# Product-key queries one head at a time, a reordered norm, and the forget product moved into the first norm, in an eight-core streaming encoder step

### What is the reference?

```python
sh1, sc1, g1, sh2, sc2, g2 = split(silu(c) @ w_ada + b_ada)      # adaLN
xm = rmsnorm(x, norm_mix) * (1 + sc1) + sh1
h = xm @ w_in            # q, k, v of two mixers, 8 forget columns, gates
logf = log_sigmoid(ff + b_forget)                                # 8 heads
merged = sigmoid(ga) * (ya @ w_branch_fox) + sigmoid(gb) * (yb @ w_branch_band)
x = x + g1 * (merged @ w_out)
xf = rmsnorm(x, norm_ffn) * (1 + sc2) + sh2
q = (xf @ w_query).reshape(-1, 8, 2, 128)                        # 8 heads, 2 halves
s = einsum('thcd,hcnd->thcn', q, sub_keys)                       # 128 keys a half
# top 16 of each half, top 16 of their 256 sums, softmax, expert numbers e
h = gelu(einsum('thkd,td->thk', expert_u[e], xf))
x = x + g2 * einsum('thk,thkd->td', g * h, expert_v[e]);  y = rmsnorm(x, norm_final)
```

### What was edited?

**First part.** The later adaLN blocks put chunk 4 and those behind it one stripe further (chunk 4 to stripe 1, chunk 7 to stripe 0), so that the bias matmul, still in stripe 0, and the matmul behind it stand in different stripes. The forget product is no longer a step of two split tiles: behind part (j, 0) a step "forget_parts" multiplies the four chunks of `value` of norm j in plain fp32 with 32 stationary columns, chunk i in stripe i, both halves of the tokens into banks 6 and 7, which add up over the four norms. DVE copies the sums out once, and the step "forget" adds the four stripes by two fp32 matmuls with a constant `add_heads`. w_forget is loaded whole (256 KB) into `prob` on ACT's queue with the constants. New waits: ACT before it writes `value` again, the first wide product for DVE's copy, POOL before it clears `q_pad`.

**Third part.** The first branch's products go to banks 4 to 7 with no slot to wait for; half of the merged rows' transposes stands ahead of the last branch product; w_out starts when the first half is turned. DVE forms x_own * gain and gain itself inside the w_out loop, so that one operation for each 512 columns is left behind the root. The queries run by single heads of 256 columns (w_query stored in tiles of four chunks), in banks 6 and 7; the transposes and key products of a head stand inside the product of the next. Retrieval is cut into `search` by heads and `choose` by pairs of heads.

```diff
             chunk = i * KPT + kk
-            q = chunk % 4
+            q = (chunk + (n >= ADA_FIRST and chunk >= 4)) % 4
             mm = pe.matmul(bank[q * QUAD:(q + 1) * QUAD, :], self.cond_act[:, chunk, :], w[:, kk * WIDE:(kk + 1) * WIDE],
                            start=(chunk < 4), stop=(chunk >= DC - 4), skip_group_check=True)
...
     for i in range(tiles):
+        if second_half and i == tiles // 2:
+            pe.wait_ge(*second_half)
...
-    ws.c.full_at.append((ws.whole_used, ws.used_whole))
+    return ws.whole_used, ws.used_whole
...
             steps.append(("part", *parts.pop(0)))
+            if steps[-1][2] == 0:
+                steps.append(("forget_parts", steps[-1][1]))
     steps += [("part", *parts.pop(0)), ("ada_turn", ADA_FIRST - 1), ("norm", NBLK - 1), ("part", *parts.pop(0))]
...
         steps.append(("part", NBLK - 1, u))
         if u % 2:
             stores.append(("kv_store", u // 2))
+        if u == 0:
+            steps.append(("forget_parts", NBLK - 1))
         some_wide(4)
         some_ada(3)
...
-    return {"forget": 2, "kv": 2, "ada": 1, "wide": 1, "part": 1}.get(
+    return {"kv": 2, "ada": 1, "wide": 1, "part": 1}.get(
...
+        w_forget = prob[:].rearrange("p (k h) -> p k h", h=QUAD)
+        f_part = s_prob[:, 0:T]
+        forget_in, forget_parts, forget_read = c.sem("forget_in"), c.sem("forget_parts"), c.sem("forget_read")
...
+                    elif name == "forget_parts":
+                        j = step[1]
+                        pe.wait_ge(affine, (j + 1) * CHUNKS)
+                        pe.wait_ge(forget_in, 16)
+                        for h in range(2):
+                            for i in range(CHUNKS):
+                                mm = pe.matmul(c.bank(6 + h)[i * QUAD:(i + 1) * QUAD, 0:HALF], w_forget[:, j * CHUNKS + i, :],
+                                               value[:, i, h * HALF:(h + 1) * HALF], start=(j == 0), stop=(j == NBLK - 1),
+                                               skip_group_check=True)
+                        mm.then_inc(forget_parts, 1)
                     elif name == "forget":
-                        narrow_product(ws, pe, c.take_slot(pe), xm_hi, xm_lo)
+                        slot = c.take_slot(pe)
+                        pe.wait_ge(forget_read, 1)
+                        for h in range(2):
+                            mm = pe.matmul(slot[h][0:H, 0:HALF], k["add_heads"][:], f_part[:, h * HALF:(h + 1) * HALF],
+                                           start=True, stop=True)
+                        mm.then_inc(c.out_ready, 1)
+                        c.count_fill()
...
                         if i == 0 and b:
                             pe.wait_ge(wide_read, b)
+                        elif i == 0:
+                            pe.wait_ge(forget_read, 1)
                         wide_tile(ws, pe, c.bank(7)[0:OWN, :], own(xm_hi), own(xm_lo), i, WIDE_TILES)
...
                     act.dma_start(k[name][:], inp[name]).then_inc(later_in, 16)
+                act.dma_start(w_forget, inp["w_forget"]).then_inc(forget_in, 16)
                 act.dma_start(past_rows[:, 0:PAST], inp["cache_logf"]).then_inc(past_in, 16)
...
                             act.wait_ge(normed_ready, i + 1)
                             if i >= 4:
                                 act.wait_ge(*lo_done[i - 4])
+                                act.wait_ge(forget_parts, i // CHUNKS)
...
+                    elif name == "forget_parts" and step[1] == NBLK - 1:
+                        dve.wait_ge(forget_parts, NBLK)
+                        for h in range(2):
+                            op = dve.tensor_copy(f_part[:, h * HALF:(h + 1) * HALF], c.bank(6 + h)[:, 0:HALF])
+                        op.then_inc(forget_read, 1)
```

PE's code of the third part, without the lines that it replaces:

```diff
+                def turn_half(src, half):
+                    slot = c.take_slot(pe)
+                    for i in range(8):
+                        mm = pe.transpose(slot[i // 4][:, (i % 4) * OWN:(i % 4 + 1) * OWN],
+                                          src[:, (half * 8 + i) * P:(half * 8 + i + 1) * P], k["ident"][0:OWN, 0:OWN])
+                    mm.then_inc(c.out_ready, 1)
+                    c.count_fill()
+                    return c.filled
+                for g in range(NBLK):
+                    fox_full.append(whole_product(ws, pe, c.bank(NBLK + g)[0:OWN, :], lambda i: y_t[:, 0, i, :], H // KPT))
+                ready = []
+                for g in range(NBLK):
                     a, _ = c.take_slot(pe)
+                    c.full_at.append(whole_product(ws, pe, a[0:OWN, :], lambda i: y_t[:, 1, i, :], H // KPT))
+                    ready.append(c.filled)
+                    if g == 2:
+                        pe.wait_ge(c.out_read, ready[1])
+                        halves = [turn_half(merged, 0)]
+                pe.wait_ge(c.out_read, ready[3])
+                halves.append(turn_half(merged, 1))
                 for n in range(NBLK):
                     a, _ = c.take_slot(pe)
+                    if n == 0:
+                        pe.wait_ge(c.out_read, halves[0])
+                    c.full_at.append(whole_product(ws, pe, a[0:OWN, :], lambda i: mixed[:, i, :], WIDE_TILES,
+                                                   (c.out_read, halves[1]) if n == 0 else None))
+                for half in range(2):
+                    pe.wait_ge(sem["modulated"], (half + 1) * NBLK // 2)
+                    halves[half] = turn_half(x_norm, half)
                 pe.wait_ge(keys_in, 16)
+                def query_turn(m):
                     a, _ = c.take_slot(pe)
+                    pe.wait_ge(query_in, m + 1)
+                    for i in range(2):
+                        mm = pe.transpose(a[:, i * OWN:(i + 1) * OWN], q_rows[:, m % 2, i * P:(i + 1) * P], k["ident"][0:OWN, 0:OWN])
                     mm.then_inc(c.out_ready, 1)
                     c.count_fill()
+                def query_scores(m):
+                    turned = c.filled
                     a, _ = c.take_slot(pe)
+                    pe.wait_ge(c.out_read, turned)
+                    for i in range(2):
+                        mm = pe.matmul(a[0:OWN, i * P:(i + 1) * P], q_t[:, m % 2, i, :], keys[:, 2 * m + i, :], start=True, stop=True)
                     mm.then_inc(c.out_ready, 1)
                     c.count_fill()
+                for m in range(H):
+                    if m >= 2:
+                        pe.wait_ge(query_in, m - 1)
+                    for i in range(HEAD_TILES):
+                        if m == 0 and i in (0, HEAD_TILES // 2):
+                            pe.wait_ge(c.out_read, halves[2 * i // HEAD_TILES])
+                        w = ws.next_whole(pe)
+                        for kk in range(TILE // HEAD):
+                            chunk = i * (TILE // HEAD) + kk
+                            mm = pe.matmul(c.bank(6 + m % 2)[0:OWN, 0:HEAD], mixed[:, chunk, :], w[:, kk * HEAD:(kk + 1) * HEAD],
+                                           start=(chunk == 0), stop=(chunk == DC - 1))
+                        mm.then_inc(ws.whole_used, 1)
+                        if m and i == 0:
+                            query_turn(m - 1)
+                        if m and i == 2:
+                            query_scores(m - 1)
+                    query_full.append((ws.whole_used, ws.used_whole))
+                query_turn(H - 1)
+                query_scores(H - 1)
```

DVE's code of the norm, of the choice among the sums, and its loop over heads:

```diff
+                    if n == 0:
+                        dve.scalar_tensor_tensor(out=gain, in0=ada_rows[:, scale_at], scalar=1.0, in1=gain,
+                                                 op0=ALU.add, op1=ALU.mult).then_inc(sem["scaled"], 1)
+                        dve.wait_ge(sem["scaled"], NBLK + 1)
+                    dve.wait_ge(sem["x2"], n + 1)
+                    dve.tensor_tensor(x_norm[:, at], x_own[:, at], gain[:, at], ALU.mult).then_inc(sem["raised"], 1)
                 dve.wait_ge(sem["squares"], NBLK)
...
-                for first in range(0, NBLK, 2):
-                    blocks = [slice(n * WIDE, (n + 1) * WIDE) for n in (first, first + 1)]
-                    for at in blocks:
-                        dve.scalar_tensor_tensor(out=x_norm[:, at], in0=x_own[:, at], scalar=col[:, 2:3], in1=gain[:, at],
-                                                 op0=ALU.mult, op1=ALU.mult).then_inc(sem["xn"], 1)
-                    for j, at in enumerate(blocks):
-                        dve.wait_ge(sem["xn"], 2 + first + j + 1)
-                        dve.tensor_tensor(x_norm[:, at], x_norm[:, at], ada_rows[:, D + at.start:D + at.stop],
-                                          ALU.add).then_inc(sem["modulated"], 1)
-                keep_turned()
+                dve.wait_ge(sem["raised"], NBLK)
+                for n in range(NBLK):
+                    at = slice(n * WIDE, (n + 1) * WIDE)
+                    dve.scalar_tensor_tensor(out=x_norm[:, at], in0=x_norm[:, at], scalar=col[:, 2:3], in1=ada_rows[:, D + at.start:D + at.stop],
```

(27 more changed lines are left out.)

163 lines of the change are left out of this document (68 added, 95 removed).

### Where does the old version spend its time?

The page is one execution under the profiler, slowest core; times in us unless marked ns, Lnnn a source line. Parts: engine busy times, 40 slices in busy tenths (PEclk is TensorE's granted clock), DMA queues, the critical chain, the costliest instruction groups (busy, mean ns, idle before and its releaser), DMA issues. The chain is left out here.

```text
span 1594.4 us, 16696 instructions; the slowest of 8 cores (1561.1 to 1594.4 us)
## 1 busy us (share of the span) xinstructions
PE 1407.2 (88%) x6988; PEld 828.2 (52%) x6988; DVE 572.4 (36%) x933; ACT 267.6 (17%) x356; POOL 326.6 (20%) x242
## 2 busy tenths in 40 slices
PE   6799899999999989999978987986666667999997
PEld 4378755678777757688733332324444442222221
DVE  2344543233223323232342203686777773000002
ACT  2122323222222211222222000111111110000000
POOL 0234120212222212222201000003223332333230
PEclk9899988789999989999989998999999999999999
DMA  9998687567778765866679997779999999999995
GB/s 294 330 296 291 213 254 224 189 198 233 242 246 243 237 222 190 265 219 204 195 260 308 315 304 241 257 257 319 345 335 340 335 343 339 337 345 336 340 338 196
DMA packets 103003, 437.41 MB, mean 274 GB/s; under 512 B 15768, under 2 KB 16032, under 8 KB 81440
## 3 DMA queue, kind: packets, MB, share of 16 engines
q1 hardware_dynamic: 71424, 260.41, 51.3%
q0 software_dynamic: 23040, 167.78, 30.7%
q10 hardware_dynamic: 8464, 8.15, 1.7%
HBM read 430.72 MB, written 5.57 MB: 274 GB/s over the span
## 5 line engine op out<-in xcount | busy, mean ns | idle before, releaser
L181 POOL TENSOR_TENSOR weight_lo<-weight_raw,weight_hi 128x1024 fp32r<-128x1024 f32 x66 | 158.9, 2416 | 531.2 <-ACT weight_hi L170 531.2
L170 ACT ACTIVATE weight_hi<-weight_raw 128x1024 fp32r<-128x1024 f32 x162 | 171.5, 1059 | 541.9 <-PE psum L320 238.1
L1180 PE MATMUL psum<-expert_rows,group_weights 128*32 128x512 f32 x640 | 244.9, 600 | 6.0 <-DVE group_weights L1389 5.2
L1378 DVE CUSTOM_DVE_ANT_0 expert_rows<-expert_rows,psum 128x2048 f32<-128x2048 f32 x80 | 183.0, 2288 | 68.5 <-DMA expert_rows<-in_expert_u,expert_index 68.4
L1170 PE MATMUL psum<-token_hi,pick_token 128*128 128x512 f32 x320 | 134.2, 419 | 80.0 <-DVE hidden L1378 79.2
L181 DVE TENSOR_TENSOR weight_lo<-weight_raw,weight_hi 128x1024 fp32r<-128x1024 f32 x96 | 121.6, 1270 | 145.2 <-ACT weight_hi L170 145.0
L320 PE MATMUL psum<-xm_hi,weight_hi 128*128 128x264 f32 x800 | 169.8, 295 | 2.4 <-DVE value_or_pad L1004 1.2
L320 PE MATMUL psum<-xm_lo,weight_hi 128*128 128x264 f32 x800 | 167.2, 291 | 0.0
L320 PE MATMUL psum<-xm_hi,weight_lo 128*128 128x264 f32 x800 | 167.1, 291 | 0.0
L1180 PEld LDWEIGHTS psum<-expert_rows,group_weights 128*32 128x32 f32 x640 | 63.3, 110 | 187.1 <-issue 150.1
L1430 POOL DMA_INDIRECT expert_rows<-in_expert_u,expert_index x80 | 75.0, 938 | 380.3 <-DVE expert_index L1364 216.5
(11 more groups left out here) (230 smaller groups left out, 1337.7 us busy)
## 6 DMA issues: line engine op xcount, KB each, us to landing
weight_raw<-in_w_ada SPq DMA_DIRECT2D x192, 512.0 KB, 8.3
weight_raw<-in_w_wide SPq DMA_DIRECT2D x96, 512.0 KB, 7.8
weight_raw<-in_w_kv SPq DMA_DIRECT2D x48, 512.0 KB, 7.0
weight_raw<-in_w_branch SPq DMA_DIRECT2D x32, 512.0 KB, 5.8
weight_raw<-in_w_out SPq DMA_DIRECT2D x32, 512.0 KB, 8.9
weight_raw<-in_w_peer_query SPq DMA_DIRECT2D x32, 512.0 KB, 5.0
weight_raw<-in_w_kv_first SPq DMA_DIRECT2D x16, 512.0 KB, 9.0
x_features<-in_x_features SPq DMA_DIRECT2D x4, 1056.0 KB, 12.3
```

The source lines that it names most:

```text
L170: act.activation(self.hi[j % SPLIT][:], self.raw[:, n % RAW], ACT.Copy).then_inc(self.rounded, 1)
L181: eng.tensor_tensor(self.lo[j % SPLIT][:], self.raw[:, n % RAW], self.hi[j % SPLIT][:].bitcast(F32), ALU.subtract).then_inc(self.divided[w ...
L1180: mm = pe.matmul(c.bank(n)[g * QUAD:(g + 1) * QUAD, :], wide_w[:, t, :], rows[:, i % RING, n * WIDE:(n + 1) * WIDE], start=(t < GROUPS), s ...
L1378: dve.tensor_tensor_reduce(out=rows[:, t % RING, :], in0=rows[:, t % RING, :], in1=c.bank(4 * (t % 2), 4), scale=1.0, scalar=0.0, op0=ALU. ...
```

### How long did it take before?

| what | us |
|---|---|
| median of 3 runs (1598.13 to 1617.46) | 1598.31 |
| the profiled execution's own time | 1596.21 |
| its span on the slowest core (core 2) | 1594.4 |
| spans of the other cores | 1561.1 to 1591.1 |

### What was predicted before the run?

PE was taken as the limit from 60 us, DMA at both ends, both from 856 to 977, waits from 989 to 1060. Terms -6.3 - 9.0 = -15.3 gave execution 1580.9, time 1583 us; eight-in-ten range 1568 to 1593.

### Did it help?

Faster: a run takes 1.0% less time than it did.

| | us |
|---|---|
| the change, median of 4 runs (1579.28 to 1586.3) | 1584.21 |
| the kernel before, median of 4 runs (1598.13 to 1617.46) | 1600.32 |
| ratio, 95% interval | 0.9899 (0.9871 to 0.9926) |

That is 1.0% faster, 16 us, which counts as no change by the 2% that a measurement of this kernel can tell. It lies 1.2 us from the predicted 1583. Its two parts were forecast as -6.3 (first part) and -9.0 (third part), and those have to be looked at apart.

What follows compares the result with a forecast made beforehand.

Steps and rivals of the forecast that it cites:

- First part, -6.3: First stage: forget product taken out and replaced by fp32 stripes, net -6.3 us, bounds -9 and -3.5.
- PE is the limit there, so all of it counts: Forget product on PE, 238.2 to 251.5 us: taking it out gains its whole duration, -13.2 us.
- 4.0 + 0.9: Ahead of the first wide product: four forget_parts steps add 4.0 us, its wait for DVE's copy 0.9.
- Bias, 0: Bias matmul in the adaLN blocks: moving its neighbour to another stripe changes nothing, 0 us.
- Rival (a): Adaln blocks: the bias does overlap its neighbours, 15 us less, 1568 us; chance 10%.
- Third part, -9.0: Third stage: branch and out products, norm and queries together save 9.0 us.
- Branch and out: Branch and out products: DMA is full, so PE's saved wait gives only -0.4 us, bounds +1 and -4.
- The norm: From 977.55 us to the first query product: fewer DVE operations behind the root, -4.8 us.
- Queries: Query products by single heads: 64.9 us with the slow start instead of 68.7, -3.8 us.
- rival (b): Third stage: its gain is eaten by DVE or DMA, giving 1587 to 1589 us; chance 17%.
- Rival (c): Queries: weight loads come into the open, 39 us if none overlapped, 1622 us; chance 3%.
- Rival (d): Forget_parts or first wide product: a wait moves to the next norm or DVE, 1590 at 7 us; chance 1%.

Runs made afterwards that it cites:

- e10: The kernel before with 14 of 16 chunks of the forget product left out (84 of its 96 matmuls) and nothing put in their place; ratio 0.9946.
- e4: The changed kernel with the bias matmul given 128 rows instead of 16, the added ones zero, in the same stripe; ratio 0.9895.
- e8: The changed kernel without the two multiplications of each choice, so wrong experts are gathered; last key product to numbers' transpose 17.7 us, as in the change.
- e9: The changed kernel with 20 useless matmuls ahead of each of two waits for DVE, before the second query turn and the forget turn; ratio 0.9889.

### Why the prediction came out where it did, step by step

**First part, -6.3; shown: 0 to -2.7.** The step that failed is "PE is the limit there, so all of it counts". The product took 11.9 us on undisturbed cores (13.2 only at the granted clock of 0.81), and e10 shows that of 10.3 us taken out 5.6 arrive. I had read the stretch 180 to 320 by its share, 132.6 of 140, and not the waits inside it: two waits for DVE of 2.7 and 1.5 us stood just around the product. In the change, from the first wide to the first key and value product, 5.3 us arrive (103.4 to 98.1). Waits took 2.1 (idle 8.0 to 10.1). The larger share is the clock, which no term of the sum held: low clock went from 2.6 to 12.5 us, at 0.47 us each 4.6.

The terms beside it held, though 4.3 us were added ahead of the first wide product and 1.0 at the start, which is what used up the rest: A is 281.5 before and 281.0 to 281.8 after. forget_parts: 1.10 us each (16 records from 182.28 to 183.38). Part to wide went from 112.2 to 116.5, +4.3 against 4.0 + 0.9, since the wait of the first wide product for DVE's copy (0.9, L295 <- L941 above, as laid out) lies in it. w_forget at the start: part (0, 0) at 67.3 in the mean of kernels that load it against 66.3 without, +1.0 against +0.8. The last sum, +1.2, cost nothing, since it runs beside adaLN calls in other stripes.

**Bias, 0: so it was.** The reason given, its 16 rows, is borne out by e4. The page cited there, the Trainium skill's "TensorEngine Tiling (Array Packing)", Key Properties, says that a change of tiling mode drains the engine. The traces agree, with 0.52 us from record to record on both sides of the 16 rows and 0.01 us behind the bias with 128 (e4); that it is a drain that takes this time, and not another effect of few rows, no run separates. Rival (a) was wrong for this change; where e4 makes it true, it brings 8 of the 15 us that it was priced at.

**Third part, -9.0; shown: -9.5 (C, four kernels against nine; -7.3 in the two traces compared first).** Branch and out: from 123.7 to 124.2 us to the last w_out matmul, over the undisturbed cores of those kernels, so +0.5 with a scatter of 1, against -0.4. That DMA sets it fits the gain of nothing and the 19 us old tile, but no run tried it. The norm: 11.90 to 7.12, -4.8 as laid out. Queries: 68.7 to 63.3, -5.4 against -3.8; the mis-sized term is above all the head, 7.48 instead of 7.67, since transposes and key products cost PE 0.56 a head rather than 0.77. The slow start was put at 2.5 us where the earlier trace rows give 15.79 - 13.75 = 2.04. Behind them 0.5 us are given back. A search took 5.54 instead of 5.25 and two heads with their choice 15.82 instead of 15.5, and 5.5 was what I had named as a sign of being wrong. Yet rival (b), DVE eating the gain, did not happen: on core 6 DVE's last choice ended at 1064.8, near the 1064.5 laid out, and PE's last adaLN product at 1064.2 instead of 1066.5, so the numbers came 1.6 us earlier than forecast. That DVE would be done 1 to 3 us ahead was wrong, by less than the forecast of PE was.

**Rival (c)**, weight loads in the open: excluded, 0.216 us a pass. **Rival (d)**: the waits that grew were not the ones I listed, but those of the second query turn (L645) and of the forget turn (L618) for DVE.

The total was near the forecast although the first part missed, and that is luck: the stretches of the traces explain 8 to 10 us of it, the undisturbed cores 13 to 15, and the rest of the 16 can be where the 0.81 fell in four runs of each kernel.

### What carries over to other kernels?

A share of busy time of 95% does not make an engine the limit: before a piece of its work is counted as gained whole, look for waits within some microseconds around it, which it may be covering, and for the granted clock that it keeps up. Matmuls in different stripes did not run together where one had 16 rows and the others 128; zeros up to 128 rows gave some 8 us here and cost about 0.5 at the start, where their bytes are loaded. Put work that needs no other engine next to the waits for DVE.

### What was not expected of the hardware?

- Useless work made a stretch shorter: with 40 matmuls in PE's waits the granted clock stayed at 2.4 GHz but for 1.1 us, and a stretch of 98 us lost 2 to 3, on two cores.
- With every choice giving the same row number (e8), the time from the numbers' transpose to the end was 577.4 us instead of 519.8, in the mean of eight cores of one execution: all cores and tokens fetched one and the same row of each table. Gathers of equal rows were slower, not faster, by 58 us.
- On cores with the clock at 0.81 in the DMA-bound stretch of the branch and out products (e9, cores 0 and 1) that stretch took 140 us instead of 124, which suggests that it is close to PE's limit too.
